# Latent-attention heads in pairs, with their rotary score products on two row halves of the array

### Which function is being tuned?

```python
q_b = (c_q @ w_uq).reshape(B, S, 8, 192)          # c_q has rank 384
q_nope, q_rope = q_b[..., :128], rope(q_b[..., 128:], positions)
kv_b = (c_kv @ w_ukv).reshape(B, S, 8, 256)       # c_kv has rank 128
k_nope, v_b = kv_b[..., :128], kv_b[..., 128:]
k_rope = rope(proj[..., OFF_MLA_KR:IN_COLS], positions)   # 64 wide, the same for all heads
# for each block of 128 tokens:
s = (einsum('bqhd,bkhd->bhqk', q_nope, k_nope)
     + einsum('bqhd,bkd->bhqk', q_rope, k_rope)) * 192 ** -0.5
o = einsum('bhqk,bkhd->bqhd', softmax(causal(s)), v_b)
mix = concatenate([o_a, o_b], axis=-1)            # o_a: window heads, 8 tiles; o_b: latent heads, 8 tiles
x = x + g1 * (mix @ w_out)
```

### What does the change do?

A unit now holds two latent heads, so there are four latent units (24 to 27) where there were eight. In the scores of a unit the two heads have a bank each. The two rotary products of a block, each with 64 rows, stand on rows 0 to 63 and 64 to 127 of the array; the rotated key KR is written to both row halves, and the padded key KRpad with its zero rows, cleared by GpSimd, is gone. A unit of a latent pair has two turns, and its softmax handles four pieces instead of two. Its out step writes two tiles with one instruction. The queue runs at 1.5 steps a tick instead of 2 here. Waits on the last unit count to 28 instead of 32. The diff, cut to its core:

```diff
@@ -649,8 +649,8 @@
     st["splits"] = st["puts"] = 0
     flushing.append("h2")
 
-    def branches(i):
-        return 1 if i >= 24 else 2
+    def tiles(x, k):
+        return [k] if x == "h2" or k < 8 else [2 * k - 8, 2 * k - 7]
 
     def attention(at, lo, n, last, x):
 
...
@@ -670,7 +670,7 @@
             side.append(s1)
 
             def s2(i=i):
-                if 0 <= i - 2 < n and branches(at + i - 2) == 2:
+                if 0 <= i - 2 < n:
                     unit("turn", at + i - 2, 1)
                 if i < n:
                     put("soft2", at + i)
...
@@ -682,15 +682,16 @@
                     unit("values", at + i - 3)
                     put("out", at + i - 3)
                     k = i - 3
-                    if at + k == 31:
+                    if at + k == 27:
                         put("warm", 1)
-                    if st["parts"] >= hl_free(x, k) and (x == "h2" or k >= 8):
+                    own = tiles(x, k)
+                    if st["parts"] >= hl_free(x, own[0]) and (x == "h2" or k >= 8):
                         flush(x)
                         st["puts"] += 1
                         P.put_no[at + k] = st["puts"]
-                        have[x] = k + 1
+                        have[x] = own[-1] + 1
                     else:
-                        got[x].append(k)
+                        got[x] += own
                 side.append(s3)
 
     st["rate"], st["gemv"] = 1.3, 0.0
...
@@ -739,8 +740,8 @@
     run(*uq)
     drain()
     run(*ukv)
-    st["rate"] = 2
-    attention(16, 8, 16, True, "h5")
+    st["rate"] = 1.5
+    attention(16, 8, 12, True, "h5")
     run(out2[0], out2[1])
     run(out2[2], out2[3])
     for up, dn in ffn2:
...
@@ -1004,11 +1004,15 @@
 
     def head_tile(i):
 
-        return ("h2", i) if i < 16 else ("h5", i - 16)
+        return ("h2", i) if i < 16 else ("h5", i - 16 if i < 24 else 2 * (i - 24) + 8)
+
+    def unit_of(x, k):
+
+        return k if x == "h2" else 16 + k if k < 8 else 24 + (k - 8) // 2
 
     def turned(i, br):
 
-        return 2 * i + br + 1 if i < 24 else 48 + i - 24 + 1
+        return 2 * i + br + 1
 
 
     def tensor_program(e):
...
@@ -1177,16 +1180,24 @@
                 mm.then_inc(p_scores, 1)
                 return
             else:
-                h = i - 24
-                w.wait_ge(v_rope, 2 + h // 2)
-                w.wait_ge(*freed("ukv", h // 2))
-                pairs = [lambda blk, n: [(qnT[:, h, 128 * blk:128 * blk + 128], knT[:, h, 0:n]),
-                                         (qrT[:, h // 2, 128 * blk:128 * blk + 128], KRpad[:, h % 2, 0:n])]]
-            for br, pair in enumerate(pairs):
+                j = i - 24
+                w.wait_ge(*freed("ukv", j))
+                for par in range(2):
+                    for blk, o, n in ((0, 0, 128), (1, 128, 256)):
+                        e.matmul(bank[4 + par][:, o:o + n], qnT[:, 2 * j + par, 128 * blk:128 * blk + 128], knT[:, 2 * j + par, 0:n],
+                                 start=blk == 0, stop=False, skip_group_check=True)
+                w.wait_ge(v_rope, 2 + j)
+                for blk, o, n in ((0, 0, 128), (1, 128, 256)):
+                    for par in range(2):
+                        rows = slice(64 * par, 64 * par + 64)
+                        mm = e.matmul(bank[4 + par][:, o:o + n], qrT[rows, j, 128 * blk:128 * blk + 128], KR[rows, 0:n],
+                                      start=False, stop=True, skip_group_check=True)
+                mm.then_inc(p_scores, 1)
+                return
+            for br, kT in enumerate((ksT, kwT)):
                 for blk, bk, o, n in ((0, bank[4], 128 * br, 128), (1, bank[5], 256 * br, 256)):
-                    pr = pair(blk, n)
-                    for j, (lhs, rhs) in enumerate(pr):
-                        mm = e.matmul(bk[:, o:o + n], lhs, rhs, start=j == 0, stop=j == len(pr) - 1, skip_group_check=True)
+                    mm = e.matmul(bk[:, o:o + n], qT[:, i, 128 * blk:128 * blk + 128], kT[:, g, 0:n], start=True, stop=True,
+                                  skip_group_check=True)
             mm.then_inc(p_scores, 1)
 
         def turn(i, br):
...
@@ -1223,8 +1234,15 @@
                 ins.then_inc(p_values, 1)
                 return
             else:
-                w.wait_ge(b_out[6], filled(("turn", i, 0), 6))
-                v = [lambda k: vb[:, k, 128 * (i - 24):128 * (i - 24) + 128]]
+                w.wait_ge(b_out[6], filled(("turn", i, 1), 6))
+                for par in range(2):
+                    c = 128 * (2 * (i - 24) + par)
+                    e.matmul(o[:, S * par:S * par + S], vb[:, 0, c:c + 128], pt[:, par, 0:256], start=par == 0, stop=False,
+                             skip_group_check=True)
+                    ins = e.matmul(o[:, S * par + 128:S * par + S], vb[:, 1, c:c + 128], pt[:, par, 256:384], start=False, stop=True,
+                                   skip_group_check=True)
+                ins.then_inc(p_values, 1)
+                return
             for br, vv in enumerate(v):
                 mm.append((o[:, 0:S], vv(0), pt[:, br, 0:256]))
                 mm.append((o[:, 128:S], vv(1), pt[:, br, 256:384]))
...
@@ -1391,7 +1409,7 @@
     def softmax_parts(i):
 
         return [(br if blk else 2 + br, 256 * br if blk else 512 + 128 * br, 128 * (blk + 1), br, blk)
-                for br in range(1 if i >= 24 else 2) for blk in (1, 0)]
+                for br in range(2) for blk in (1, 0)]
 
     def unit_buffers(i):
         local = i if i < 16 else i - 16
...
@@ -1609,13 +1627,17 @@
                 w.wait_ge(p_values, i + 1)
                 if i in P.put_no:
                     w.wait_ge(p_part, P.hl_free(*head_tile(i)))
-                    e.activation(HI[:, head_tile(i)[1], :], bank[7][:, 0:S], ACT.Copy).then_inc(a_put, 1)
+                    m = head_tile(i)[1]
+                    if i < 24:
+                        e.activation(HI[:, m, :], bank[7][:, 0:S], ACT.Copy).then_inc(a_put, 1)
+                    else:
+                        e.activation(HI[:, m:m + 2, :], two(bank[7]), ACT.Copy).then_inc(a_put, 1)
                 else:
                     dst = qT[:, i, :] if i < 16 else qaT[:, i - 16, :]
                     e.activation(dst, bank[7][:, 0:S], ACT.Copy).then_inc(b_out[7], 1)
             elif name == "hsplit":
                 x, k, n = arg
-                w.wait_ge(b_out[7], filled(("values", k + n - 1 + (16 if x == "h5" else 0)), 7))
+                w.wait_ge(b_out[7], filled(("values", unit_of(x, k + n - 1)), 7))
                 w.wait_ge(p_part, P.hl_free(x, k))
                 src = qT if x == "h2" else qaT
                 e.activation(HI[:, k:k + n, :], src[:, k:k + n, :], ACT.Copy).then_inc(a_hsplit, 1)
...
@@ -1856,12 +1878,14 @@
                 e.scalar_tensor_tensor(CQL[:, 3, :], reg[0][:, 0:S], gkv[:, 0:1], CQH[:, 3, :].bitcast(F32),
                                        ALU.mult, ALU.subtract).then_inc(v_latlo, 1)
                 w.wait_ge(l_rope, 48)
-                w.wait_ge(o_zero, 1)
                 e.tensor_tensor(ropeT[0:64, :], reg[1][0:64, 0:S], cosT[0:64, :], ALU.mult)
                 e.tensor_tensor(ropeU[0:64, :], reg[1][64:128, 0:S], sinT[64:128, :], ALU.mult).then_inc(out_sem, 1)
                 w.wait_ge(out_sem, s["free"][1])
-                e.tensor_tensor(KRpad[0:64, 0, :], ropeT[0:64, :], ropeU[0:64, :], ALU.add)
-                e.tensor_tensor(KRpad[64:128, 1, :], ropeT[0:64, :], ropeU[0:64, :], ALU.add).then_inc(v_rope, 1)
+                w.wait_ge(a_norm, 16)
+                w.wait_ge(v_norm, 16)
+                for par in range(2):
+                    ins = e.tensor_tensor(KR[64 * par:64 * par + 64, :], ropeT[0:64, :], ropeU[0:64, :], ALU.add)
+                ins.then_inc(v_rope, 1)
             elif kind == "uq":
                 j = s["arg"]
                 w.wait_ge(l_rope, 48)
...
@@ -2042,7 +2066,7 @@
                     w.wait_ge(v_rstd, 3)
                 for j, o, n, br, blk in softmax_parts(i):
                     src = bank[5][:, 256 * br:256 * br + 256] if blk else bank[4][:, 128 * br:128 * br + 128]
-                    by_branch = 16 <= i < 24
+                    by_branch = i >= 16
                     if by_branch:
                         src = bank[4 + br][:, 128:384] if blk else bank[4 + br][:, 0:128]
                     if i < 24:
...
@@ -2086,11 +2108,15 @@
                 if i in P.put_no:
                     m = head_tile(i)[1]
                     w.wait_ge(a_put, P.put_no[i])
-                    e.tensor_tensor(LO[:, m, :], bank[7][:, 0:S], HI[:, m, :].bitcast(F32),
-                                    ALU.subtract).then_inc(b_out[7], 1)
+                    if i < 24:
+                        e.tensor_tensor(LO[:, m, :], bank[7][:, 0:S], HI[:, m, :].bitcast(F32),
+                                        ALU.subtract).then_inc(b_out[7], 1)
+                    else:
```

(28 more changed lines are left out.)

### Where does the old version spend its time?

How to read it: one execution, slowest core, us unless ns; L and a number is a source line. 1 busy time by engine, 2 the same in 40 slices (tenths; PEclk the granted TensorE clock), 3 DMA queues, 4 the chain that set the end, 5 groups by cost and what they waited for, 6 DMA issues and landing times.

```text
span 2108.9 us, 29184 instructions
## 1 busy us (share of the span) xinstructions
PE 2092.4 (99%) x11368; PEld 1800.6 (85%) x11368; DVE 1513.3 (72%) x2015; ACT 1060.5 (50%) x1530; POOL 18.4 (1%) x34
## 2 busy tenths in 40 slices
PE   9999999999999999999999999999999999999998
PEld 7888888888888888888888898888888888888887
DVE  6869666789889888998766776577655555556555
ACT  6754555554444434444456665565444444344443
POOL 0000000000000000000000000000000000000000
PEclk9999999999999999999999999999999999999999
DMA  8787334788888999989865525455555555555553
GB/s 325 266 319 267 129 112 162 284 327 321 324 335 327 366 363 352 347 328 331 308 254 182 204 93 185 173 210 200 184 195 190 190 200 184 196 190 190 197 182 121
DMA packets 74711, 506.64 MB, mean 240 GB/s; under 512 B 8602, under 2 KB 9098, under 8 KB 16720
## 3 DMA queue, kind: packets, MB, share of 16 engines
q1 hardware_dynamic: 70992, 489.45, 64.0%
q0 software_dynamic: 2864, 14.55, 1.8%
q10 hardware_dynamic: 720, 0.79, 0.1%
HBM read 502.58 MB, written 2.18 MB: 239 GB/s over the span
## 4 chain that ended last, share of the span: by engine, by line
PE 94%; DVE 2%; ACT 2%; DMA 2%; issue 0%; SPq 0%; DVEq 0%; ACTq 0%
PE region L1149 41%; PE region L1083 30%; PE region L1087 15%; PE region L1138 2%; PE bank L1232 1%; PE bank L1189 1%; DMA m_RAW<-in_nsa_w_in 1%; PE region L1139 1%; PE bank L1198 1%; PE bank L1122 1%; ACT m_WHI L1512 1%; PE bank L1245 1%; DMA m_xT<-in_x 0%; DVE m_WLO L1904 0%; PE bank L1175 0%
## 5 line engine op out<-in xcount | busy, mean ns | idle before, releaser
L1904 DVE TENSOR_TENSOR m_WLO<-m_RAW,m_WHI 128x1024 fp32r<-128x1024 f32 (+3 forms) x729 | 869.2, 1206 | 478.9 <-ACT m_WHI L1512 449.8
L1512 ACT ACTIVATE m_WHI<-m_RAW 128x1024 fp32r<-128x1024 f32 (+3 forms) x729 | 753.0, 1044 | 666.8 <-PE region L1149 311.0
L1149 PE MATMUL region<-m_WHI,m_HL 128*128 128x512 f32 x1152 | 361.5, 395 | 0.7 <-DVE m_HL L2097 0.5
L1083 PE MATMUL region<-m_HL,m_WHI 128*128 128x512 f32 x1472 | 357.6, 393 | 1.2 <-DVE m_kcT L1808 1.2
L1083 PE MATMUL region<-m_H,m_WHI 128*128 128x512 f32 x1376 | 328.7, 391 | 0.0
L1083 PEld LDWEIGHTS region<-m_HL,m_WHI 128*128 128x128 f32 x1472 | 269.5, 188 | 53.6 <-DVE m_kcT L1808 1.5
L1083 PEld LDWEIGHTS region<-m_H,m_WHI 128*128 128x128 f32 x1376 | 252.8, 188 | 48.9
L1149 PEld LDWEIGHTS region<-m_WHI,m_HL 128*128 128x128 f32 x1152 | 212.8, 188 | 43.6 <-issue 1.4
L1940 DVE CUSTOM_DVE_ANT_0 m_RAW<-m_RAW,m_CROW,m_consts 128x2048 f32<-128x2048 f32 x96 | 225.2, 2345 | 0.7 <-DMA m_RAW<-in_w_mod 0.7
L1149 PE MATMUL region<-m_WLO,m_HL 128*128 128x512 f32 x576 | 224.7, 390 | 0.0
L1149 PE MATMUL region<-m_WHI,m_HIDL 128*128 128x512 f32 (+1 forms) x512 | 198.3, 387 | 0.0
(11 more groups left out here) (334 smaller groups left out, 1763.7 us busy)
## 6 DMA issues: line engine op xcount, KB each, us to landing
m_RAW<-in_w_ff SPq DMA_DIRECT2D x124, 1024.0 KB, 4.8
m_RAW<-in_w_mod SPq DMA_DIRECT2D x96, 1024.0 KB, 6.3
m_RAW<-in_ffn_w_in SPq DMA_DIRECT2D x88, 1024.0 KB, 6.0
m_RAW<-in_ffn_w_out SPq DMA_DIRECT2D x44, 1024.0 KB, 6.9
m_RAW<-in_nsa_w_in SPq DMA_DIRECT2D x36, 1024.0 KB, 6.2
m_RAW<-in_nsa_w_out SPq DMA_DIRECT2D x16, 1024.0 KB, 4.8
m_RAW<-in_w_out SPq DMA_DIRECT2D x16, 1024.0 KB, 4.8
m_RAW<-in_w_first SPq DMA_DIRECT2D x8, 1024.0 KB, 5.9
```

The costliest lines, as they stand in the source:

```text
L1083: mm = e.matmul(region[s["reg"]][:, b, :], hi[:, i, c:c + 128], both[:, k + a + i, :, :].rearrange("p a s -> p (a s)"), start=k + a + i == ...
L1149: mm = e.matmul(o, lhs, rhs, start=start and i == 0, stop=fin and i == 2, skip_group_check=True)
L1512: e.activation(WHI[u % 4][:, 0:(z - a) * ncol], raw[:, a * ncol:z * ncol], ACT.Copy).then_inc(a_hi, 1)
L1904: e.tensor_tensor(WLO[u % 4][:, 0:m], raw[:, a * ncol:z * ncol], WHI[u % 4][:, 0:m].bitcast(F32), ALU.subtract).then_inc(v_lo, 1)
```

### How long did it take before?

| | |
|---|---|
| median of 3 runs | 2107.76 us (2107.29 to 2107.88) |
| profiled execution, own time | 2110.69 us |
| its span in the trace | 2108.9 us |
| TensorE matmuls busy | 2092.4 us, 99% of the span |
| VectorE, ScalarE busy | 1513.3 us (72%), 1060.5 us (50%) |
| granted TensorE clock | 0.999 of full speed |
| 1281 to 1340 us (latent heads inside the out-projection) | TensorE 58.5 of 59.0 us busy, VectorE 33.3, ScalarE 32.7 |

### Faster or slower?

About level: a run takes 0.24% more time than it did.

The changed kernel takes 2112.88 us (median of 9 runs, 2111.36 to 2114.87) against 2107.60 us (9 runs, 2107.06 to 2107.88): 1.0024 times as long, 95% interval 1.0015 to 1.0032. It is slower, by 5.3 us.

A forecast was written before the change was run, and what follows sets the result against it. TensorE was taken to set the pace, busy 58.5 of 59.0 us where the change acts. 2107.8 - 1.8 (row halves) + 4.0 (wait) = 2110.0, lowered to 2109.3 us for possible overlap; range 2105.0 to 2112.0.

The forecast's parts named there:

- The main cause: Split of tiles 5 to 7 before the out-projection: TensorE was to wait about 4.5 us for it, against 0.5 before.
- The step that failed: TensorE's wait for the split of tiles 5 to 7 was counted as 4.0 us added, with nothing after it.
- The sum: Whole kernel: 2107.8 - 1.8 for the row halves + 4.0 for the added wait = 2110.0 us.
- The term that was too large: Rotary products in latent scores: row halves take 0.86 us a pair instead of 1.31, gaining 0.45, four pairs 1.8 us.
- The allowance that had no ground: Chain from softmax to split of tiles 5 to 7: more might overlap than counted, so 2110.0 became 2109.3 us.
- Slower and not the same: Whole kernel: slower by over 0.2% was given 0.14, within 0.2% 0.78, faster by over 0.2% 0.08.
- a wait of 8 us: Strongest way to slower: weight splits and turn copies, 0.4 to 1.2 us each, also precede the split; 2113.5 us.

### Why was the prediction wrong?

**The main cause, which was forecast.** The change is slower because at 1.5 steps a tick the split of tiles 5 to 7 (the outputs of the last three window units) into high and low parts is planned too late, behind the softmax of a latent pair, and TensorE stands idle for it: 4.25 us in the trace after, 0.49 us before. The estimate was 4.5 us, by the right chain: maxima, four exponentials, the wide copy, the split, 6.1 us in all, as measured from the end of the scores (1304.49) to the first matmul behind the split (1310.60). With the same pairs and row halves, but the three window units split straight from the bank, the wait was gone and the kernel took 2106.32 us against 2108.13 for the kernel before in the same series. With nothing but the lower rate put into the kernel before, the wait was 3.58 us and the kernel took 2117.12 us, 3.2 us of which are two later waits that the changed kernel does not have. The larger unit adds to it: with the pairs at the old rate the wait was 2.29 us.

**The step that failed: a wait was priced at its own length.** The sum held the wait and nothing after it. But TensorE's granted clock fell from 2.4 to 1.2 GHz about 1.1 us after the wait, and 3.8 us ran at a mean of 0.56, which is 1.7 us more. This term was missing. Without it the 2112.88 us measured would have been about 2111.2, inside a range that ended at 2112.0; added to the sum's 2110.0 it gives 2111.7, so it is the larger but not the only part of the miss. That the idleness does it is shown by the kernel in which useless matmuls filled the wait: the split came as late, the clock stayed at 1.00, and the loss was 2.6 us instead of 5.3. The medians of the two kernels come from two series and their intervals overlap; the clock does not, at 0.999 in all ten runs with the filling and at 0.998 or 0.997 in all nine without. The Trainium skill's page "TensorE: Matmul & The Clock Gate", Part 1, says that "the default state is throttled, and activity releases the throttle"; the traces agree, with a fall behind 4.25 us of idleness, and one within the 3.58 us of the kernel before at the lower rate, while 2.29 us (the traced run of the changed kernel at the old rate) left the clock at 1.00.

**The term that was too large: 1.8 us from the row halves.** The price was 0.86 us for eight row-half matmuls, from start to start of the next group, and 0.85 us was measured. What that left out lies outside these two starts: the full-array products ahead took 1.41 us instead of 1.31, and the two matmuls behind 0.57 where their steady pace is 0.46. A pair gains 0.25 us and not 0.45, four pairs 1.0 us; the kernel without the wait bears it out with 1.2. The Trainium skill's page "TensorEngine Tiling (Array Packing)", Key Properties, says: "Changing tiling mode (not just tile) drains the TensorE". The trace agrees as far as time goes, with about 0.1 us ahead of the row halves and 0.1 us behind them; that it is a drain, no run here shows.

**The allowance that had no ground.** 2110.0 was lowered to 2109.3 because part of the chain might overlap. The wait added 3.8 us where the sum had 4.0, so at most 0.2 of these 0.7 us came. With the terms as measured, 2107.6 + 3.8 + 1.7 - 1.0 = 2112.1 us, and the median is 2112.88. What is left, 0.8 us, was not traced down; the runs of the changed kernel spread over 3.5 us where the kernel before, in that series, spread over 0.8, and one trace shows only one length of the stretch at half clock; the slowest run, 2114.87 us, has the lowest granted clock of the nine.

**Slower and not the same.** A loss of over 0.2% was given 0.14. The way to it was thought to be a wait of 8 us, with weight splits and turn copies ahead of the split as well. No such wait came; the clock's fall behind the one wait that was forecast, and the smaller gain of the pairs, were enough.

### What carries over to other kernels?

When units of work become larger or their queue slower, look again at everything that stands behind them in an in-order queue: here a split that needs no result of the new unit waited for the softmax of that unit, and took back more than the change gained. Price a wait of TensorE by its own length and then by what the clock does behind it, and read the gain of packed products from the last full-array matmul before to the first steady one after, not between the packed ones. If such a wait can't be removed, matmuls of no use kept the clock up here, but letting the three tiles go straight to their place was better by 4.4 us (2106.32 against 2110.70).

### What did the runs show of the hardware?

In the traced runs a single wait of 3.58 or 4.25 us cost more than itself: the matmuls behind it ran at one half of the full clock for 5.2 and 3.4 us. With the shorter wait the fall came some 2.1 us after its start, with the longer one about 1.1 us after work had begun again, and over a wait of 2.29 us there was none; so no length of wait is shown to be safe. Going from full-array to row-half float32 products and back cost about 0.1 us ahead of them and 0.1 us behind, beside products that themselves took 0.85 us for a pair instead of 1.31.
